# Every second feed-forward weight chunk from the 25th on issued by GpSimd on the software queue

## What was changed

GpSimd issues the chunks 97, 99, ..., 201 (every odd one from 97 on except the last, 203), 53 of the 132 feed-forward chunks, with the same wait for the buffer and the same bytes. SyncE issues all the others in order. Each of the five buffers that GpSimd fills has a second semaphore for what it loads, and ScalarE waits on that one for these chunks. Ten is even, so from chunk 97 on a buffer is filled by one of the two engines alone (SyncE alone has the five others, and the last chunk). Nothing in the splitting or in the products changes.

```diff
+POOL_FROM = N_FFN0 + 24
+
+
+def by_pool(i):
+
+    return i >= POOL_FROM and i != LAST and i % 2 == 1
...
         raw_in = [sem(f"raw_in{i}") for i in range(14)]
+        pool_in = {raw_slot(i): sem(f"raw_in_by_pool{raw_slot(i)}") for i in range(POOL_FROM, POOL_FROM + 10) if by_pool(i)}
...
             if i in (0, LAST):
                 return (first_in if i == 0 else last_in)[n], 16
+            if by_pool(i):
+                return pool_in[raw_slot(i)], 16 * sum(by_pool(j) and raw_slot(j) == raw_slot(i) for j in range(i + 1))
             return raw_in[raw_slot(i)], 16 * (uses(raw_slot, i) - (raw_slot(i) == raw_slot(0)))
...
             for i in (N_IN, N_IN - 3, N_IN - 2, N_IN + 1, N_IN + 2, N_IN - 1, *range(N_IN + 3, N_CHUNKS)):
-                load(sp, i)
+                if not by_pool(i):
+                    load(sp, i)
...
             pool.wait_ge(w_used, N_FFN0)
             pool.dma_start(gf[0:MINE, :], bass.AP(gain_f.tensor, gain_f.offset, [[0, MINE], [1, D]])).then_inc(gf_in, 16)
+            for i in range(POOL_FROM, N_CHUNKS):
+                if by_pool(i):
+                    load(pool, i)
             pool.wait_ge(gf_in, 16)
```

## The computation

```python
x = x + jnp.einsum('btm,md->btd', mix, w_o)
h2 = rmsnorm(x, norm2_g)
f = jax.nn.silu(jnp.einsum('btd,df->btf', h2, w_ffn_gate)) * jnp.einsum('btd,df->btf', h2, w_ffn_up)
x = x + jnp.einsum('btf,fd->btd', f, w_ffn_down)
y = rmsnorm(x, final_norm_g)      # D = 2048, FF = 5632, all float32
```

## Baseline

| | |
|---|---|
| median of 3 runs | 846.4 us (846.2 to 848.83) |
| the profiled execution: span of the slowest core | 846.2 us |
| spans of the 8 cores | 840.8 to 846.2 us |
| busy: TensorE, VectorE, ScalarE, GpSimd | 804.1, 522.9, 455.2, 76.6 us |
| bytes moved by DMA, mean rate | 215.32 MB, 254 GB/s |
| hardware queue (SyncE): packets, MB | 32270, 204.22 |
| software queue (GpSimd): packets, MB | 2368, 10.46 |

### One profiled run, no edit

The page is one execution under the profiler, slowest core; times in us unless marked ns, Lnnn a source line. Parts: engine busy times, 40 slices in busy tenths (PEclk is TensorE's granted clock), DMA queues, the critical chain, the costliest instruction groups (busy, mean ns, idle before and its releaser), DMA issues.

```text
span 846.2 us, 10169 instructions; the slowest of 8 cores (840.8 to 846.2 us)
## 1 busy us (share of the span) xinstructions
PE 804.1 (95%) x4334; PEld 579.8 (69%) x4334; DVE 522.9 (62%) x362; ACT 455.2 (54%) x395; POOL 76.6 (9%) x99
## 2 busy tenths in 40 slices
PE   4899999999999999999999999999999998999995
PEld 3899988887889778786665666666655554555553
DVE  4973434423433216236787888888877777777786
ACT  5632333413334207345668777777666566656666
POOL 3920000011000115300002000000000000000001
PEclk9999999999999999999999999999999999999999
DMA  8744165264533454798999999999999999999991
GB/s 263 246 144 152 73 224 206 102 234 143 183 112 95 161 166 133 246 305 219 281 341 330 341 343 344 335 332 343 344 338 339 338 344 344 333 340 347 343 314 58
DMA packets 34683, 215.32 MB, mean 254 GB/s; under 512 B 4973, under 2 KB 5022, under 8 KB 15550
## 3 DMA queue, kind: packets, MB, share of 16 engines
q1 hardware_dynamic: 32270, 204.22, 71.6%
q0 software_dynamic: 2368, 10.46, 4.4%
HBM read 212.89 MB, written 1.78 MB: 254 GB/s over the span
## 4 chain that ended last, share of the span: by engine, by line
PE 63%; DMA 25%; DVE 5%; ACT 3%; POOL 2%; issue 1%; SPq 0%; DVEq 0%; ACTq 0%; POOLq 0%
PE psum L572 17%; PE psum L574 16%; PE psum L573 16%; DMA pooling_memory<-in_w_down 10%; DMA pooling_memory<-in_w_up 6%; PE psum L631 6%; DMA pooling_memory<-in_w_gate 6%; DVE w_lo L549 2%; DVE inputs_split L1444 2%; PE psum L593 2%; DMA general<-in_xT 1%; ACT w_hi L544 1%; PE psum L830 1%; DMA general<-in_cache_kT 1%; PE psum L1088 1%
## 5 line engine op out<-in xcount | busy, mean ns | idle before, releaser
L549 DVE TENSOR_TENSOR w_lo<-w_raw,w_hi 128x1536 fp32r<-128x1536 f32 (+4 forms) x76 | 141.4, 1867 | 152.1 <-ACT w_hi L544 151.8
L544 ACT ACTIVATE w_hi<-w_raw 128x1536 fp32r<-128x1536 f32 (+4 forms) x76 | 116.0, 1533 | 150.3 <-PE psum L574 81.5
L572 PE MATMUL psum<-w_hi,inputs_split 128*128 128x384 f32 (+4 forms) x432 | 149.6, 346 | 0.3 <-ACT general L1227 0.3
L573 PE MATMUL psum<-w_hi,inputs_split 128*128 128x384 f32 (+4 forms) x432 | 144.4, 334 | 0.0
L574 PE MATMUL psum<-w_lo,inputs_split 128*128 128x384 f32 (+4 forms) x432 | 144.3, 334 | 0.0
L572 PE MATMUL psum<-w_hi,mix_split 128*72 128x512 f32 x264 | 106.1, 402 | 5.3 <-DVE w_lo L549 3.7
L573 PE MATMUL psum<-w_hi,mix_split 128*72 128x512 f32 x264 | 104.5, 396 | 0.0
L574 PE MATMUL psum<-w_lo,mix_split 128*72 128x512 f32 x264 | 104.4, 395 | 0.0
L572 PEld LDWEIGHTS psum<-w_hi,inputs_split 128*128 128x128 f32 (+2 forms) x432 | 77.2, 179 | 21.3 <-issue 19.5
L631 PE MATMUL psum<-inputs_split,w_hi 128*128 128x260 f32 x384 | 65.2, 294 | 15.8 <-DVE inputs_split L1444 12.6
L573 PEld LDWEIGHTS psum<-w_hi,inputs_split 128*128 128x128 f32 (+2 forms) x432 | 77.3, 179 | 2.3 <-issue 0.2
(11 more groups left out here) (249 smaller groups left out, 1221.7 us busy)
## 6 DMA issues: line engine op xcount, KB each, us to landing
w_raw<-in_w SPq DMA_DIRECT2D x47, 768.0 KB, 5.4
w_raw<-in_w_gate SPq DMA_DIRECT2D x10, 1024.0 KB, 14.6
w_raw_low_place<-in_w_gate SPq DMA_DIRECT2D x9, 1024.0 KB, 20.1
w_raw_high_place<-in_w_up SPq DMA_DIRECT2D x9, 1024.0 KB, 20.8
w_raw_low_place<-in_w_up SPq DMA_DIRECT2D x9, 1024.0 KB, 23.1
w_raw_high_place<-in_w_down SPq DMA_DIRECT2D x9, 1024.0 KB, 26.7
w_raw_low_place<-in_w_down SPq DMA_DIRECT2D x9, 1024.0 KB, 26.3
w_raw_high_place<-in_w_gate SPq DMA_DIRECT2D x8, 1024.0 KB, 25.2
```

The costliest lines, as they stand in the source:

```text
L544: act.activation(w_hi[split_slot(i)][:, x], raw[raw_slot(i)][:, x], ACT.Copy).then_inc(whi_done, 1)
L549: dve.tensor_tensor(w_lo[split_slot(i)][:, x], raw[raw_slot(i)][:, x], w_hi[split_slot(i)][:, x].bitcast(F32), ALU.subtract).then_inc(wlo_ ...
L572: pe.matmul(out, a_hi_, b_hi_, start=first, stop=False, skip_group_check=True)
L573: pe.matmul(out, a_lo_, b_hi_, start=False, stop=False, skip_group_check=True)
```

## Forecast, written ahead of the run

The prediction took transfers as the bound, with only the order of arrival moving. About half each on +2 us (equal shares) and +5 to 6 us (software queue behind) gave +3.5 us: 849.5 us, range 842 to 858.

## Measured

The edit cost 0.78% of the run time.

The kernel with the change takes 854.27 us (median of 4 runs, 852.98 to 854.45), the one before 846.61 us beside it: ratio 1.0078, 95% interval 1.0062 to 1.0095. It is slower by 0.8%. In some executions the cores of one die show a lower granted clock and take a few per cent longer; ratios, and times of whole kernels where nothing else is said, are of executions without that. In the profiled executions the median span of the eight cores goes from 842.5 to 849.6 us, and the median end of the last matmul from 834.5 to 839.8 us. So some 5.3 us are lost before the last matmul ends and 1.7 us behind it; the rest of the 7.7 us is the distance from the median core to the slowest one.

A forecast was written before the change was run, and what follows sets the result against it.

The forecast's parts named there:

- The transfers are the bound: Where the change acts, from 440 us on: DMA share 0.99 to 1.00 at 332 to 344 GB/s, bytes unchanged.
- SyncE's issues are not the limit: Weight stream: the transfer engines stay full, so halving SyncE's issues gains nothing.
- With equal shares: End of stream: even and odd chunk land together, chunk 200 up to 3.06 us later; about +2 us, about half.
- the software queue falls behind: End of stream: software queue gets a fifth of the rate, chunk 201 lands last; +5 to 6 us, about half.
- The sum: Whole kernel: about half on each order of arrival, +3.5 us; 849.5 us, range 842 to 858.
- A second queue fills gaps and raises the rate: About 500 to 830 us: rate up 2%, -6.6 us, less 2 for the order: 842 us; strongest way to the other side.

## Review

### Why the prediction was right in direction and range, and where its steps missed

The main cause of the measured loss is the second queue at the end of the stream: its chunks land with the first queue's or ahead of their turn, and more work is left when the last bytes are there. The kernel with the change took 854.27 us against 846.61 us; 5.3 us of the 7.7 us are a later end of the matmuls (839.8 against 834.5 us, median of eight cores). The last chunk landed 1.5 us later, and the work behind that landing grew from 5.9 to 9.3 us. With the odd chunks on ScalarE's hardware queue in place of GpSimd's software queue the matmuls ended at 840.0 us, so their delay is not a matter of software. With GpSimd issuing only the first 27 of the 53 chunks and SyncE all from 151 on, they ended at 834.5 us, so their delay is not a price of each chunk. In two cores of the run with ScalarE's queue the chunks landed one by one, and the work behind the last landing was 6.1 and 7.1 us, against 8.6 to 11.8 us in the six cores with pairs. The second cause is GpSimd's closing drain, 9.42 us in place of 5.08 us, which ends 1.6 to 1.8 us behind SyncE where it used to end 2.6 us ahead.

Point by point:

- *The transfers are the bound and SyncE's issues are not the limit.* Right. The DMA share was 1.00 before and after, with 341.1 and 339.6 GB/s from 480 to 800 us (medians). Halving SyncE's issues bought nothing.
- *With equal shares, an even chunk lands together with the odd one behind it, and that costs about 2 us.* The mechanism was right. Where both queues had chunks on the way each moved half (1.03 and 1.02 MB in 6 us), and in core 7 chunks 200 and 201, counted from 0 to 203 in their order of use, landed at 825.7 and 826.4 us. The size was too small: about 5 us, not 2. The term let chunk 200 come up to 3.06 us later and kept 2 us of that. Chunk 200 landed 4.2 us later (824.2 against 820.0 us, medians), ScalarE took it up 5.1 us later, and all of that stayed in the time, since 14.1 us of work stood behind it before and 14.8 us after.
- *Or the software queue falls behind, chunk 201 lands last, +5 to 6 us.* Wrong in direction. That came from one load of 576 KB that took 9.0 us beside a full hardware queue, read as a share of a fifth. With the change the software queue's chunks ran ahead: from 640 us on issue to landing took 16.7 to 24.9 us (median of each core), and 26.2 to 27.0 us for SyncE's. ScalarE waited for the even chunks. The +5 to 6 us of this branch lie near the measured 5.3 us by luck, as the chunks that were late are the other queue's. One short load's time from issue to landing is not the share that its queue gets. The trace of the kernel before had the share: of the 9.0 us 2.7 pass before the first packet starts and 1.0 behind the end of the last, and in between the two queues share alike. Core 7 of the kernel before, 452 to 456 us, packets, MB, share of the 16 engines:

```profile
q0 software_dynamic: 86, 0.55, 50.2%
q1 hardware_dynamic: 69, 0.43, 46.5%
```

- *The sum was +3.5 us, half of +2 and half of +5 to 6; the time 849.5 us in 842 to 858 us.* The time lay in a range of 16 us, but 4.8 us above the figure, and the kernel lost more than twice the 3.1 us that the figure has over the 846.4 us of before. The sum itself slips: half of each is 3.75 us, and 846.4 and 3.5 are 849.9 us. The term for the pairs is 3 us short, and a term of 1.7 us was left out altogether: the drain, the instruction that closes GpSimd's part of the program. The profile before had it in view, GpSimd's 5.08 us drain ending 2.6 us ahead of SyncE. Nothing in it told that it would grow with the issues. It was 5.08, 7.3, 7.8 and 9.42 us with 0, 27, 33 and 53 more of them, 82 ns each (with 33, four cores of one execution had 7.6 us), and 9.42 us also with 53 more issues that carried no weights. With the odd chunks on ScalarE's queue it was 5.09 us, and five of those runs took 850.3 to 851.6 us.
- *A second queue fills gaps and raises the rate.* It didn't: the rate was 0.5% lower, 0.56 MB less moved by 800 us, or 1.6 us at that rate, and the last chunk landed 1.5 us later. That two queues bring this about isn't shown, as it is one execution of each kernel. With GpSimd starting at chunk 137 the bytes moved by 800 us were those of before (206.1 MB), the last chunk landed at 827.8 us, 1.0 us earlier than before, and the matmuls still ended at 839.3 us.

What stays open: whether the order can be set right with two queues. The chunks that land together are those that are issued close together. With the change an odd chunk goes out 2.5 us behind its even predecessor and lands with it. When GpSimd issued each of its chunks three chunks later, each went out 0.27 us behind the even chunk three behind it and landed with that one, the waits moved to the odd chunks, and the last matmul of the six cores with a full clock ended at 841.3 us. An even spacing came about in two cores only, where a clock of 0.81 from 480 to 600 us had kept TensorE from running out of chunks: issues 2.6 to 3.5 us apart, landings 2.2 to 3.9 us apart. No edit brought it about, so it shows no way to hold it. Their last matmuls ended at 837.6 and 839.1 us; with the first 27 chunks only, the same cores at the same clock ended at 834.4 and 835.4 us, but had moved 0.8 and 0.9 MB more by 480 us, which is 2.3 and 2.7 us at 341 GB/s. By this estimate about 1 us is left of the loss.

### What to carry to other kernels

When transfers bound a stage and are used in a fixed order, one queue in that order was best at the end here: a second queue added no bandwidth and made chunks land in pairs or ahead of their turn, and what counts is how much work is left when the last bytes land. A hole in the middle (8 us with GpSimd starting at chunk 137) cost little as the transfer engines stayed full, so judge such a change by its last few chunks. Read a queue's share from its packets while both queues are busy, and not from the time of one load. Count also what an idle engine's issues leave for the close of the program.

### What the runs showed of the hardware beyond the forecast

- GpSimd's closing drain grows by 82 ns for each software-queue DMA that it has issued (5.08 us with the 31 of the kernel before, 9.42 us with 84), the same for 53 loads of 1 MiB and 53 of 8 to 16 KB.
- Two queues of 1 MiB loads got equal halves as soon as both had work, though one was deeper: software with one or two chunks on the way beside hardware with seven, 1.76 and 1.69 MB in 10 us; hardware beside hardware, 1.06 and 1.00 MB in 6 us. The sum stayed at about 340 GB/s.
- With one 576 KB load cut into 54 pieces of one or two rows a core moved 0.8 MB less in 50 us (15.95 against 16.8 MB), and the kernel ended later than that explains.
